# A decoder layer's post-norm, residual and first up-projection pair on one Trainium2 core: both tiles multiplied input by input, squares summed in column strips, post-norm weight on ScalarE

### What does this kernel compute?

```python
h = _rmsnorm(x, g_mix_pre)
...
mix = jnp.concatenate([a, p.astype(a.dtype)], axis=-1)
x = x + _rmsnorm(jnp.einsum('btm,md->btd', mix, w_o), g_mix_post)
f, new_conv = _conv_ffn(_rmsnorm(x, g_ffn_pre), conv_buf, w_up, conv_w, conv_b, w_down)
x = x + _rmsnorm(f, g_ffn_post)
...
# _rmsnorm: x * rsqrt(mean(x * x) + 1e-6) * g
# _conv_ffn: h = x @ w_up; c = conv_b + causal depthwise conv of width 3 over h;
#            gate, val = split(c); y = (silu(gate) * val) @ w_down
```

### What does the change do?

Both up tiles of the first pair are multiplied input by input, six matmuls for each input block, into banks 2 and 3; the four chunks of the first pair are loaded in the order first half of tile 0, first half of tile 1, second half of tile 0, second half of tile 1. The fourth chunk is converted ahead of the root of the post-norm. The squares of `x1` go into four buffers and are summed four at a time, each into its own strip of 32 columns of the array (32 rows of bank 4); a copy on ScalarE and one full-width matmul, placed behind the first chunk of pair 1, add the strips. The weight of the post-norm is applied by ScalarE (`gain`) during the output projection, and the residual works on two input blocks in one instruction. Three of the chunks of pair 1 are converted ahead of the second norm's root.

```diff
--- before.py
+++ after.py
@@ -403,6 +403,7 @@
     o_ready = sem("o_ready")
     o_scaled = sem("o_scaled")
     xt_ready = sem("xt_ready")
+    o_gained = sem("o_gained")
     y_prod_ready = sem("y_prod_ready")
     y_sum_done = sem("y_sum_done")
     y_act = sem("y_act")
@@ -588,7 +589,8 @@
                 for j in range(4):
                     load(r, C_UP + j, a["w_up"][2 * r + j // 2, :, (j % 2) * CW:(j % 2 + 1) * CW])
 
-            load_up(0)
+            for j in range(4):
+                load(0, C_UP + j, a["w_up"][j % 2, :, (j // 2) * CW:(j // 2 + 1) * CW])
             with sp.Fori(1, FT) as i:
                 load_up(i)
 
@@ -819,6 +821,12 @@
                 nc.scalar.activation(sample_columns(h_hi, g), out_by_head(g), ACT.Copy).then_inc(so_hi, 1)
             hi_chunk(ae, 0, C_WOA + 3)
 
+            def gain(k):
+
+                ae.wait_ge(sq_ready, KM + k + 1)
+                nc.scalar.activation(part[:, k, L:], part[:, k, L:], ACT.Copy,
+                                     scale=par[:, G2 + k:G2 + k + 1]).then_inc(o_gained, 1)
+
             for j in range(KM):
                 if j < KM - 1:
                     hi_chunk(ae, 0, C_WOA + 4 + j)
@@ -826,15 +834,26 @@
                 if j >= 2:
                     ae.wait_ge(sq_used, KM + j - 1)
                 nc.scalar.activation(sq[:, j % 2, L:], part[:, j, L:], ACT.Square).then_inc(sq_ready, 1)
+                if j:
+                    gain(j - 1)
+            hi_chunk(ae, 0, C_UP + 3)
             root(2, L)
-            hi_chunk(ae, 0, C_UP + 3)
+            gain(KM - 1)
             for k in range(KM):
-                ae.wait_ge(xt_ready, k + 1)
+                ae.wait_ge(xt_ready, k // 2 + 1)
                 nc.scalar.activation(h_hi[:, k, L:], x1[:, k, L:], ACT.Copy,
                                      scale=par[:, G3 + k:G3 + k + 1]).then_inc(h_hi_ready, 1)
-                ae.wait_ge(sq_used, 2 * KM + k - 1)
-                nc.scalar.activation(sq[:, k % 2, L:], x1[:, k, L:], ACT.Square).then_inc(sq_ready, 1)
+                if k >= 4:
+                    ae.wait_ge(sq_used, 2 * KM + 4 * (k // 4))
+                elif k >= 2:
+                    ae.wait_ge(rms_ready, 2)
+                nc.scalar.activation(squares[k % 4][:, L:], x1[:, k, L:], ACT.Square).then_inc(sq_ready, 1)
+                if k in (12, 14):
+                    hi_chunk(ae, 0, C_UP + 4 + (k - 12) // 2)
             ae.dma_start(xscr, x1[:, :, N_META:]).then_inc(x_spilled, 16)
+            ae.wait_ge(sq_used, 3 * KM - 1)
+            nc.scalar.activation(sumsq[:, L:], bank[4][:, L:T], ACT.Copy).then_inc(x_sums_ready, 1)
+            hi_chunk(ae, 0, C_UP + 6)
             root(3, L)
             ae.wait_ge(conv_par_loaded, 16)
 
@@ -854,14 +873,16 @@
             def ffn_pair(r, p, last=False, first=False):
 
                 widths = [down_width(C_DOWN + j) if last else CW for j in range(4)]
-                hi_chunk(ae, r, C_UP + 4, widths[0])
                 if not first:
+                    hi_chunk(ae, r, C_UP + 4, widths[0])
                     gated_hi(r - 1)
-                hi_chunk(ae, r, C_UP + 5, widths[1])
+                if not first:
+                    hi_chunk(ae, r, C_UP + 5, widths[1])
                 if not first:
                     ae.wait_ge(g_lo_ready, r)
                 conv_bias(r, p, 0)
-                hi_chunk(ae, r, C_UP + 6, widths[2])
+                if not first:
+                    hi_chunk(ae, r, C_UP + 6, widths[2])
                 ae.wait_ge(conv_ready, r + 1)
                 nc.scalar.activation(act[:, 0, :], act[:, 0, :], ACT.Silu).then_inc(silu_ready, 1)
                 hi_chunk(ae, r, C_UP + 7, widths[3])
@@ -1380,17 +1401,20 @@
                     lo_chunk(dve, nc.vector, lo_dve, 0, C_WOA + 4 + j)
             dve.wait_ge(o_ready, KM)
             add_squares(2 * KM, squares[(KM - 1) % 2], L)
+            lo_chunk(dve, nc.vector, lo_dve, 0, C_UP + 3)
             inv_rms(2, L)
 
-            def residual(k):
-
-                o = part[:, k, L:]
-                nc.vector.scalar_tensor_tensor(o, o, par[:, G2 + k:G2 + k + 1], rms[:, L:],
-                                               ALU.mult, ALU.mult).then_inc(o_scaled, 1)
-
-            def residual_added(k):
-
-                dve.wait_ge(o_scaled, k + 1)
+            def residual(n):
+
+                dve.wait_ge(o_gained, 2 * n + 2)
+                o = part[:, 2 * n:2 * n + 2, L:]
+                by_token = rms[:, L:].unsqueeze(1).broadcast_to([P, 2, TU])
+                nc.vector.tensor_tensor(o, o, by_token, mul).then_inc(o_scaled, 1)
+
+            def residual_added(n):
+
+                dve.wait_ge(o_scaled, n + 1)
+                k = slice(2 * n, 2 * n + 2)
                 nc.vector.tensor_tensor(x1[:, k, L:], x1[:, k, L:], part[:, k, L:], ALU.add).then_inc(xt_ready, 1)
 
             def stage_hi_lo(k):
@@ -1400,23 +1424,25 @@
                                                ALU.subtract).then_inc(h_lo_ready, 1)
 
             dve.wait_ge(x1_loaded, 64)
-            for k in range(KM):
-                residual(k)
-                if k >= 1:
-                    residual_added(k - 1)
-                if k >= 3:
-                    stage_hi_lo(k - 3)
-            residual_added(KM - 1)
-            for k in range(KM - 3, KM):
-                stage_hi_lo(k)
-            lo_chunk(dve, nc.vector, lo_dve, 0, C_UP + 3)
+            residual(0)
+            residual_added(0)
+            for n in range(1, KM // 2):
+                residual(n)
+                stage_hi_lo(2 * n - 2)
+                residual_added(n)
+                stage_hi_lo(2 * n - 1)
+            stage_hi_lo(KM - 2)
+            stage_hi_lo(KM - 1)
+            for n in range(4, 7):
+                lo_chunk(dve, nc.vector, lo_dve, 0, C_UP + n)
             inv_rms(3, L)
 
-            def scaled_up(r, p, v):
+            def scaled_up(r, p, v, first=False):
 
                 f = 2 * r + v
-                dve.wait_ge(chunk_used, C_UP + 4 * r + 2 * v + 2)
-                nc.vector.tensor_tensor(up[:, p, v, :], bank[(T_UP + v) % 2][:, L:T], rms[:, L:],
+                dve.wait_ge(chunk_used, C_UP + 4 * r + 2 * v + 2 + (2 if first else 0) * (1 - v))
+                ps = bank[2 + v if first else (T_UP + v) % 2]
+                nc.vector.tensor_tensor(up[:, p, v, :], ps[:, L:T], rms[:, L:],
                                         mul).then_inc(up_ready, 1)
                 dve.wait_ge(up_ready, f + 1)
                 st.then(nc.vector.tensor_copy(uplast[:, bass.ds(f, 1), :],
@@ -1450,14 +1476,16 @@
             def ffn_pair(r, p, last=False, first=False):
 
                 widths = [down_width(C_DOWN + j) if last else CW for j in range(4)]
-                lo_chunk(dve, nc.vector, lo_dve, r, C_UP + 4, widths[0])
                 if not first:
+                    lo_chunk(dve, nc.vector, lo_dve, r, C_UP + 4, widths[0])
                     gated(r - 1, 1 - p)
-                scaled_up(r, p, 0)
-                lo_chunk(dve, nc.vector, lo_dve, r, C_UP + 5, widths[1])
+                scaled_up(r, p, 0, first)
+                if not first:
+                    lo_chunk(dve, nc.vector, lo_dve, r, C_UP + 5, widths[1])
                 conv_taps(r, 0, p)
-                lo_chunk(dve, nc.vector, lo_dve, r, C_UP + 6, widths[2])
-                scaled_up(r, p, 1)
+                if not first:
+                    lo_chunk(dve, nc.vector, lo_dve, r, C_UP + 6, widths[2])
+                scaled_up(r, p, 1, first)
                 lo_chunk(dve, nc.vector, lo_dve, r, C_UP + 7, widths[3])
 
             STEPS_PER_PAIR = 7
@@ -1836,33 +1864,43 @@
                 keep_clock(KEEP // 4, cols)
 
             pe.wait_ge(o_ready, KM)
-            out = bank[T_UP % 2][:, L:T]
+
+            def x1_squares(g):
+
+                pe.wait_ge(sq_ready, 2 * KM + 4 * g + 4)
+                for j in range(4):
+                    last = mm(bank[4][32 * j:32 * j + 32, L:T], con[:, ONE:ONE + 32], squares[j][:, L:],
+                              start=(g == 0), stop=(g == 3))
+                last.then_inc(sq_used, 4 if g < 3 else 3)
+
             for k in range(KM):
-                if k % 8 == 0:
-                    lo_wait(pe, 0, C_UP + k // 8)
+                c, i = C_UP + 2 * (k // 8), k % 8
+                if i == 0:
+                    lo_wait(pe, 0, c + 1)
                 pe.wait_ge(h_lo_ready, KM + k + 1)
-                s, i = (C_UP + k // 8) % RING, k % 8
-                w_hi, w_lo = (w[:, s, i * P:(i + 1) * P] for w in (hi, lo))
-                mm(out, w_hi, h_hi[:, k, L:], start=(k == 0), stop=False)
-                mm(out, w_hi, h_lo[:, k, L:], start=False, stop=False)
-                last = mm(out, w_lo, h_hi[:, k, L:], start=False, stop=(k == KM - 1))
-                if i == 7:
-                    last.then_inc(chunk_used, 1)
-                pe.wait_ge(sq_ready, 2 * KM + k + 1)
```

(25 more changed lines are left out.)

### Where does the old version spend its time?

The page is one execution under the profiler, slowest core; times in us unless marked ns, Lnnn a source line. Parts: engine busy times, 40 slices in busy tenths (PEclk is TensorE's granted clock), DMA queues, the critical chain, the costliest instruction groups (busy, mean ns, idle before and its releaser), DMA issues.

```text
span 1164.4 us, 26058 instructions
## 1 busy us (share of the span) xinstructions
PE 1148.1 (99%) x9172; PEld 1115.7 (96%) x9172; DVE 799.1 (69%) x1505; ACT 529.3 (45%) x753; POOL 58.0 (5%) x82
## 2 busy tenths in 40 slices
PE   8999999999998999999999999999999999999997
PEld 7989999788996999999999999999999999999997
DVE  4667997785578777777777777777777444444443
ACT  7333333443346545455554545454555343433332
POOL 2730000033000000000000000000000000000000
PEclk9999999999999999999999999999999999999999
DMA  7677678979851655545555555555556766666651
GB/s 275 198 231 248 207 232 282 312 259 303 295 178 64 219 198 168 187 164 189 169 180 180 171 187 165 186 167 186 164 186 200 241 184 176 179 181 182 182 162 75
DMA packets 76856, 230.37 MB, mean 198 GB/s; under 512 B 9312, under 2 KB 24768, under 8 KB 75504
## 3 DMA queue, kind: packets, MB, share of 16 engines
q1 hardware_dynamic: 69392, 212.82, 57.1%
q10 hardware_dynamic: 4480, 9.01, 2.3%
q0 software_dynamic: 2944, 8.03, 2.1%
HBM read 223.25 MB, written 15.78 MB: 205 GB/s over the span
## 4 chain that ended last, share of the span: by engine, by line
PE 94%; DVE 3%; ACT 1%; DMA 1%; issue 0%; SPq 0%; DVEq 0%; ACTq 0%
PE bank L1528 30%; PE bank L1529 29%; PE bank L1531 29%; DMA raw<-in_w_ik 1%; PE bank L1725 1%; DVE lo L447 1%; PE bank L1749 1%; PE bank L1589 1%; ACT hi L439 0%; PE bank L1906 0%; DVE part L1388 0%; PE bank L1713 0%; PE bank L1852 0%; DVE h_lo L1398 0%; ACT h_hi L662 0%
## 5 line engine op out<-in xcount | busy, mean ns | idle before, releaser
L1528 PE MATMUL bank<-h_hi,hi 128*128 128x266 f32 (+1 forms) x2096 | 603.1, 288 | 0.9 <-DVE lo L447 0.8
L1531 PE MATMUL bank<-h_hi,lo 128*128 128x266 f32 (+1 forms) x2096 | 601.5, 287 | 0.0
L1529 PE MATMUL bank<-h_lo,hi 128*128 128x266 f32 (+1 forms) x2096 | 600.7, 287 | 0.0
L447 DVE TENSOR_TENSOR lo<-raw,hi 128x1024 fp32r<-128x1024 f32 (+2 forms) x362 | 431.7, 1198 | 221.4 <-ACT hi L439 202.4
L439 ACT ACTIVATE hi<-raw 128x1024 fp32r<-128x1024 f32 (+2 forms) x362 | 373.0, 1034 | 271.7 <-PE bank L1531 236.3
L1528 PEld LDWEIGHTS bank<-h_hi,hi 128*128 128x128 f32 x2096 | 395.9, 189 | 9.1 <-issue 7.8
L1529 PEld LDWEIGHTS bank<-h_lo,hi 128*128 128x128 f32 x2096 | 394.4, 188 | 0.2
L1531 PEld LDWEIGHTS bank<-h_hi,lo 128*128 128x128 f32 x2096 | 394.2, 188 | 0.0
L1529 PE MATMUL bank<-g_lo,hi 128*128 128x264 f32 x704 | 200.5, 285 | 0.0
L1531 PE MATMUL bank<-g_hi,lo 128*128 128x264 f32 x704 | 199.6, 284 | 0.0
L1528 PE MATMUL bank<-g_hi,hi 128*128 128x264 f32 x704 | 199.4, 283 | 0.0
(11 more groups left out here) (284 smaller groups left out, 607.3 us busy)
## 6 DMA issues: line engine op xcount, KB each, us to landing
raw<-in_w_up SPq DMA_DIRECT2D x176, 512.0 KB, 3.8
raw<-in_w_in SPq DMA_DIRECT2D x56, 512.0 KB, 4.9
raw<-in_w_down SPq DMA_DIRECT2D x64, 448.0 KB, 3.5
raw<-in_w_o SPq DMA_DIRECT2D x32, 512.0 KB, 5.2
raw<-in_w_down SPq DMA_DIRECT2D x32, 512.0 KB, 3.8
kscr<-in_cache_k SPq DMA_DIRECT2D x64, 128.0 KB
mixed<-kscr SPq DMA_DIRECT2D x8, 512.0 KB, 7.6
cache_ring<-kscr SPq DMA_DIRECT2D x8, 512.0 KB, 9.4
```

Of the source, the lines that this page charges most:

```text
L447: ops.tensor_tensor(lo[:, s, 0:width], raw[:, s, 0:width], hi[:, s, 0:width].bitcast(F32), ALU.subtract).then_inc(done, 1)
L1528: mm(out, w_hi, x_hi[:, k, first:], start=(opens and done == 0), stop=False)
L1529: mm(out, w_hi, x_lo[:, k, first:], start=False, stop=False)
L1531: last = mm(out, w_lo, x_hi[:, k, first:], start=False, stop=(closes and done == total))
```

### How long did it take before?

| | before |
|---|---|
| time, median of 3 runs | 1165.97 us (1165.16 to 1167.02) |
| span of the profiled execution | 1164.4 us |
| TensorE matmul busy | 1148.1 us, 99% |
| VectorE busy | 799.1 us, 69% |
| ScalarE busy | 529.3 us, 45% |
| chain that ended last | PE 94%, DVE 3%, ACT 1%, DMA 1% |
| mean granted TensorE clock | 0.998 of full speed |

### What happened to the run time?

The kernel needs nearly the same time, 0.22% more.

The changed kernel takes 1168.38 us (median of 12 runs, 1167.73 to 1169.70) against 1165.51 us of the kernel before: slower by 2.9 us, ratio 1.0022, 95% interval 1.0015 to 1.0029. The profiled executions show the same size: spans of 1167.2 and 1164.4 us.

What follows compares the result with a forecast made beforehand. TensorE, full from 375.08 us on, sets the end, so its arrival at pair 2 counts: near 397.3 instead of 393.2 us, 4 us late after delays before, inside and behind the pass; forecast 1169.8 us, range 1165.0 to 1173.0.

Steps and rivals of the forecast that it cites:

- The fourth chunk ahead of the root: Ahead of the pass: its load lands only at 352.83, delaying the root; rms ready near 356.6 instead of 354.4 us.
- The cycle of a group: Inside the pass: four inputs, with a square waiting for the previous strip sum, take 5.2 us, against 4.6 before.
- The two chunk conversions inside the pass: Inside the pass, on ScalarE: two chunk conversions add 2 us.
- The end of the pass: The mixed pass ends near 381.3 us, where tile 1 ended before, so that tile's gain is eaten.
- Chunk 7: Behind the pass: its low part comes about 8.2 us after the total's start; TensorE has 6.4 us work, waits 1.8.
- Pair 2: Behind the pass: scaling of tile (1,0) costs 2 us more waiting; the pair opens near 397.3 us, 4 us late.
- The other side: If group waits overlap and the root isn't delayed, the pass ends near 374, time 1162 us; faster had chance 0.16.

### Why was the prediction right, and which of its steps missed?

The main cause of the slowdown is that the pass over the 16 inputs, from the first matmul of the first up pair to the first matmul of the next pair, got 3.9 us longer (21.2 against 17.3 us), and most of that is one wait. The squares of four inputs are summed together, each in a strip of the array, and have just four buffers. So the square of inputs 4, 8 and 12 waits on ScalarE for the sum of the group before, the high part of the next input stands behind it on the same engine, and VectorE and TensorE stand behind that. With eight buffers in place of four, and nothing else changed, the pass took 17.5 us and the kernel 1165.19 instead of 1168.38 us.

The second cause lies behind the pass: the sums of the strips have to be copied and added, and that stood behind the first chunk of pair 1 (the second pair of up tiles; the pairs are counted from 0, and so are chunks, four to a pair, and tile (1,0) is the gate tile of pair 1). With the addition moved ahead of that chunk the kernel took 1167.15 us; with both edits 1163.45 us, 2.1 us less than the kernel before. The effects add, and without these two parts the change would have made the kernel faster.

Point by point. The trace of the changed kernel reaches the stage 0.8 us later than that of the kernel before, already at the first tile of the output projection (306.1 against 305.3 us), ahead of everything that was changed. So 0.8 us are taken off its times where they are held against predicted ones.

- **The fourth chunk ahead of the root.** The prediction said that its load lands only at 352.8 us and so holds back the norm by 2.2 us. That step failed. In the kernel before the load was issued at 341.67 us and took 4.4 us; the chunk was converted only at 352.83 because the root came first in ScalarE's order. In the changed kernel it was converted at 351.73, with no wait for the load. The norm was ready 0.6 us later, counted from the first output-projection tile, and not 2.2. A conversion that starts right behind other work on its engine says nothing about when its data came.
- **The cycle of a group.** Predicted 5.2 us for four inputs, measured 5.14 us (364.08 to 369.22). The pieces were right: two pair operations and `h_lo` on VectorE, six matmuls, the strip sum with its latency, a square and a high part on ScalarE.
- **The two chunk conversions inside the pass.** Predicted to add 2 us; the waits grew from 0.93 to 1.86 us at the first, and 1.18 us came up at the second: 2.1 us.
- **The end of the pass.** Predicted 381.3, measured 379.76, which is 379.0 on the clock of the trace of before: earlier by 2.3 us. 1.6 us of it are the wrong term for the fourth chunk. Another 0.6 us is the start: from the norm to the first matmul the changed kernel took 2.7 instead of 3.3 us, which the prediction had not counted.
- **Chunk 7.** A wait of 1.8 us was predicted and 1.72 us measured. What was not foreseen is that the 24 matmuls of chunk 7 then ran at half clock and took 4.7 instead of 3.0 us. It cost nothing: with idle matmuls in the wait chunk 7 ran at full clock, the wait in front of pair 2 was 1.85 instead of 0.34 us, and the kernel took 1168.44 us.
- **Pair 2.** Predicted at 397.3 us, 4 us late; measured at 396.14, which is 395.3 on the clock of the trace of before, against 393.35 there: 2.0 us late. From the end of the pass to pair 2 it was 16.0 us by the prediction and 16.4 us by the trace. The step was sound in its cause: tile (1,0) is scaled behind the gate of pair 0, and that follows the conversion of chunk 8.
- **The other side.** The prediction's way to a faster kernel was that the group waits overlap and the root isn't delayed, with 1162 us. The root was hardly delayed (0.6 us), but the group waits did not overlap. With the waits taken away and the total moved the kernel took 1163.45 us.

The forecast was 1169.8 us, 3.8 us above the 1165.97 us then known; measured are 2.9 us. The direction and the mechanism held. The size is closer than the steps deserve, and that is in part luck: in the stage that was changed 4.0 us were predicted and 2.0 measured, too much by the term for the fourth chunk above all, and the other 0.9 us of the measured difference belong to no step of the prediction.

The saving in TensorE time was real and was not worth much here. The sum of a group in strips holds up the matmuls around it by 0.8 us (the last matmul before it starts at 378.96, the second behind it at 379.99, 1.03 us for what takes 0.25 us without a sum); four full-width sums at 0.45 us each, counted in the same way, are 1.8 us. The Trainium skill, "TensorE: Matmul & The Clock Gate", section "Why this matters for your kernels", says that small matmuls put into distinct column groups run concurrently; the trace agrees, with the first three strips starting at 379.17, 379.18 and 379.19. But TensorE had room in this pass, as it waited there for `h_lo` four times, 3.2 us in all. With the squares summed at full width again, one input at a time, the pass took 19.2 instead of 21.2 us, since nothing waited for a group, and the root followed 0.6 instead of 3.7 us behind its end.

What stays open: that kernel still took 1169.68 us. In its trace the store of `x1` met the weight loads and took 13.2 instead of 8.2 us, ScalarE waited for it, TensorE then stood for 5.14 us, and half clock at the head of pair 2 cost 1.5 us more. How fast it would be with the store out of the way was not tried. Of the 2.9 us between the two kernels, 2.0 lie between the first output-projection tile and pair 2. Another 0.8 us of the traces lie ahead of changed arithmetic, where the eight traces scatter by 1.6 us, and no run assigns them. The parts that apply the weight on ScalarE and the residual to two inputs at once were never run alone, nor was the second tile in the pass: with it taken out the kernel took 1172.43 us, but TensorE ran at half clock for some 13 us of the trace.

### What carries over to other kernels?

When a change gathers several small products into one step, count the buffers: if there are only as many as the step takes, the producer stops at each step, and everything behind it in its engine's order stops too; twice as many cost memory only and were worth 3.2 us here. Work that is moved into a stage which another engine paces can be nearly free there (with eight buffers the pass took 17.5 us with 48 matmuls more, against 17.3 before), but it also removes the cover of what comes behind. Of the 5.9 us of TensorE that were moved here, the best kernel, with eight buffers and the total moved, got back 2.1. So follow the chain behind the stage (total, root, scaling, next conversion) to the point where TensorE meets it again. A result that such a chain starts from belongs ahead of bulk work, even if TensorE waits half a microsecond for it.

### What the hardware did that was not expected

With only three matmuls for each input and the sums in strips (the kernel with the second tile taken out of the pass), TensorE was busy 3.5 and then 3.3 of 5 us, waited in this stretch never longer than 0.92 us, and its granted clock was 0.50 (1.2 GHz) from about 368 to 381 us. In the changed kernel, busy 3.9, 4.4, 4.4 and 3.5 of 5 us with waits up to 1.5 us, it stayed at 1.00 over the pass. A single wait does not decide it either: in the changed kernel chunk 7 ran mostly at half clock behind a wait of 1.72 us, while in the kernel with eight buffers chunk 7 kept full clock behind a wait of 1.72 us too. Pair 2 kept full clock behind waits of 1.59 and 1.85 us in the kernels with the total moved and with idle matmuls, and lost it behind one of 1.86 us with eight buffers. What decides is not shown.

What half clock costs depends on who waits. In front of a wait it cost nothing: the kernel with 12 idle matmuls ahead of chunk 7 kept the clock and took 1168.44 us, against 1168.38. At the head of pair 2, where TensorE sets the pace, it cost 1.5 us: from there to the end the two traces in which the clock fell there are 772.6 us long, and those of the kernel before, the changed one, and the ones with the total moved, with the total moved and eight buffers, and with idle matmuls 771.1 us.
